# Two-chunk stretches for the expert weights of a hybrid decoder step, with both expert results fetched together

## The chip, the core and the metric

The kernel runs on one core of a Trainium2 chip. The metric is the device time of one execution, in microseconds (us). The engines are named as in the profile: PE is the matrix engine (PEld its weight loads), DVE the vector engine, ACT the activation engine, POOL the GpSimd engine, SP the engine that only issues transfers. They run at the same time and wait for each other through semaphores.

## What is computed

One inference step of a two-layer decoder for 256 prompt tokens and 8 sample tokens, 264 rows in all. Layer 0 (gated delta rule, cross-attention, dense feed-forward) and the mixer of layer 1 are the same before and after. The change is in the last part, the mixture of experts of layer 1 and the closing layer norm:

```
def moe_swiglu(x, w_router, w_gu, w_down):
    logits = jnp.einsum('btd,de->bte', x, w_router).astype(jnp.float32)
    top_val, top_idx = lax.top_k(logits, TOP_K)          # TOP_K = 2 of N_EXP = 8
    gates = jax.nn.softmax(top_val, axis=-1)
    combine = jnp.einsum('btk,btke->bte', gates, one_hot(top_idx, N_EXP))
    for e in range(N_EXP):
        y = y + combine[..., e:e + 1] * swiglu(x, w_gu[e], w_down[e])
...
x = layer_norm(ALPHA * x + f, ln2_g[i], ln2_b[i])
```

`swiglu` is `(silu(x @ gate) * (x @ up)) @ down` with D_MODEL = 1024 and D_FF = 3584. One expert has 42 MB of fp32 weights (28 for gate and up, 14 for down).

## The kernel before

**The units.** Weights come from HBM in units of 1 MB (128 partitions by 2048 fp32 values, `UNIT`), 42 for each expert. SP issues one transfer for each into one of six half slots (`half_slots`, `HALVES`). ACT copies a landed unit, rounded, into the first part of one of three buffers (`split_w`, `SPLITS`; the function is `unit_hi`), and DVE writes the remainder, the unit less its rounded copy, into the second part (`unit_lo`). PE multiplies with both: the function `three` adds rounded by rounded, remainder of the activations by rounded weights, and rounded activations by remainder. So a unit is 12 matmuls with 512 columns. PE then counts up `units_used`, which lets ACT refill that buffer. `unit_hi` and `unit_lo` of a unit u run when unit u-3 is used; SP issues unit u when unit u-6 is split.

**The order of an expert.** The hidden width of 3584 is cut into seven chunks of 512 columns (`NG`, `FC`). The list `ORDER` takes, chunk by chunk, gate and up in two units each (halves of the rows, 512 columns wide, so pieces of 2 KB in HBM), and then the two down units of the chunk before. Gate of chunk c sums into PSUM bank c%2, up into bank 2+c%2, the result of the expert into banks 6 and 7. Around them stand small steps:

- after the second gate unit ACT applies silu (`hsil`, line 1054), after the second up unit DVE makes the product (`hgu`, which counts up `h_ready`);
- PE transposes a chunk of the product (`transpose_h`, line 1662) after the next chunk's second gate unit, and ACT and DVE split the transpose (`hidden_T`, into `split_he`);
- gate of chunk c waits until the product of chunk c-2 is there, since it overwrites the bank that silu of chunk c-2 read.

**From one expert to the next.** Ahead of the last two down units PE transposes the last chunk of the product and the rows of the next expert (`gather`); their split (`split_xe`) is done by ACT and DVE after the first unit of the next expert. ACT copies the expert's result to SBUF (`copy_y`) and SP stores it in a table in HBM (`y_sent`). Experts 0 to 6 are a loop, expert 7 stands by itself and has its result added from PSUM.

**The picks.** Each token has two rows in that table, its first and its second expert. POOL fetches the rows of the first pick into `x1r` (indirect transfers, line 775); DVE multiplies them by the gate and adds them into `acc` (`add_pick(0)`, line 1574), at the 30th unit of expert 7. Only then does POOL fetch the second pick into the same buffer, and DVE adds it at the 36th unit.

**The tail.** The 264 rows of `acc` are two tiles of 128 rows and one of 8. The order is (2, 0, 1), so the 8-row tile comes first. DVE computes statistics, ACT the root, DVE scales and shifts (lines 1643 to 1646). For the 8-row tile DVE does only one operation; POOL does the multiplication by `ln2_g` and the addition of `ln2_b` (lines 780 and 781). ACT issues the three output transfers.

Of the kernel before, what the change touches and what calls it, by code (L numbers as in the profile page):

```python
# [23 lines left out]
ALU = mybir.AluOpType  # L24
# [3 lines left out]
P = 128  # L28
D = 1024
# [213 lines left out]

LN_PARTS = {(0, 0): 0, (0, 1): KT // 2, "v": KT, (1, 0): KT + GB // 2}
# [6 lines left out]
def hybrid_step(nc, a, out):  # L251
# [4 lines left out]
    with ExitStack() as ctx:  # L256
# [153 lines left out]
        hgu = place(2, FC, base=y0 + 2 * FC)  # L410
        sel = place_r("sel", 3, P, base=arena0 + 8192)
# [110 lines left out]
        def _(sp):  # L522
# [15 lines left out]
            def load_unit(u, w_gu, w_down, half, by_rows):  # L538
# [5 lines left out]
                if by_rows:  # L544
                    w = w[i * rows // 2:(i + 1) * rows // 2, c0:c0 + cols]
                else:
                    w = w[:, c0 + i * cols // 2:c0 + (i + 1) * cols // 2]
                k = UNIT // (cols if by_rows else cols // 2)
# [6 lines left out]
            for u in range(UNITS):  # L555
# [5 lines left out]
                load_unit(u, a["ffn_w_gu"][0], a["ffn_w_down"][0], half, False)  # L561
            mixer_slabs(1)

            def expert_unit(e, t, u):
                if t is not None:

                    sp.wait_ge(sig("unit_split"), t * UNITS + (UNITS + u - HALVES + 1))
                load_unit(u, a["moe_w_gu"][0][bass.ds(e, 1)][0], a["moe_w_down"][0][bass.ds(e, 1)][0], EXPERT_HALVES[u % HALVES], True)
# [54 lines left out]
        def _(pool):  # L623
# [157 lines left out]
            step(pool.tensor_tensor(s_row, s_row, ln_bc[0:NS, 1, :], ALU.add))  # L781
            pool.sem_inc(sig("fin_s_ready"), 1)
# [3 lines left out]
        def _(act):  # L786
# [259 lines left out]
            def expert(t):  # L1046

                for u in range(SPLITS, UNITS):
                    kind, c, i = ORDER[u - SPLITS]
# [1181 lines left out]
```

## Time and profile before

| | us |
|---|---|
| median of 3 runs | 1897.54 |
| lowest and highest | 1895.24, 1901.89 |
| profiled execution, its own time | 1893.81 |
| span of its trace, first to last instruction | 1892.0 |
| PE busy in it | 1753.8 |
| DVE, ACT, POOL busy in it | 1247.4, 965.7, 119.9 |

The experts take the second half: the first matmul of expert 0 starts 883.29 us after the start of the span, and the last matmul with weights ends near 1864 us. A timeline row gives the start, the time, the engine, the line of the kernel, the operation, the tiles (written, then read), the count of merged instructions, and in brackets how long the engine had been idle before and what released it. DVE and ACT are pipelined a little, so that two instructions in a row start closer to each other than one of them lasts.

### The profile page before, as it was taken

What the parts mean: (1) busy time and instruction counts of PE and PEld (TensorE: products, weight loads), DVE (VectorE), ACT (ScalarE), POOL (GpSimd) and SP (SyncE); (2) the same over time, 40 slices, a digit from 0 to 9 for tenths busy, and PEclk for the clock granted to TensorE, in tenths of its full rate; (3) what the DMA queues carried; (4) which work ended last, traced back from release to release, by engine and by line L of the source; (5) the groups of instructions that cost most, each with busy time, mean ns of one, the idle gap of its engine ahead of it and who ended that gap; (6) DMA issues with size and microseconds to landing.
All of it is one profiled execution on the core that took longest, in us unless ns stands there. A gap on an engine that the chain in (4) does not pass through costs nothing.

```text
span 1892.0 us, 23579 instructions
## 1 busy us (share of the span) xinstructions
PE 1753.8 (93%) x8937; PEld 1469.7 (78%) x8938; DVE 1247.4 (66%) x1132; ACT 965.7 (51%) x847; POOL 119.9 (6%) x115
## 2 busy tenths in 40 slices
PE   7999898769999898989999999999999999999984
PEld 6866778569999866667887888878878788787873
DVE  3462445456665503124888888888888888888886
ACT  1342012143333213114777777777777777777762
POOL 4000252000000000002000000000000000000121
PEclk9998588889999999686999999999999999999997
DMA  8532011158877353024999999999999999999990
GB/s 278 180 135 99 1 35 33 53 200 302 291 265 215 131 175 134 1 90 159 384 377 355 392 356 374 384 352 394 377 357 387 342 396 375 355 386 356 389 355 24
DMA packets 217429, 484.52 MB, mean 256 GB/s; under 512 B 7600, under 2 KB 38475, under 8 KB 217315
## 3 DMA queue, kind: packets, MB, share of 16 engines
q1 hardware_dynamic: 205648, 439.99, 64.4%
q0 software_dynamic: 10880, 41.36, 6.3%
q10 hardware_dynamic: 830, 2.21, 0.3%
q8 instruction: 47, 0.77, 0.2%
q14 instruction: 24, 0.20, 0.0%
HBM read 452.43 MB, written 31.24 MB: 256 GB/s over the span
## 4 chain that ended last, share of the span: by engine, by line
PE 69%; DVE 7%; ACT 3%; issue 2%; DMA 0%; POOL 0%; DVEq 0%; ACTq 0%
PE ps L1665 67%; DVE split_w L1103 3%; PE ps L1662 2%; ACT split_w L1020 1%; DVE sb L1103 1%; DVE sb L1349 1%; DMA sb<-y_sent_rows,rowidx 0%; POOL sb L775 0%; ACT sb L940 0%; PE ps L1813 0%; DVE sb L1574 0%; DVE split_he L1103 0%; DVE sb L1374 0%; ACT sb L1054 0%; DVE sb L1645 0%
## 5 line engine op out<-in xcount | busy, mean ns | idle before, releaser
L1103 DVE TENSOR_TENSOR split_w<-half_slots,split_w 128x2048 fp32r<-128x2048 f32 x378 | 859.6, 2289 | 211.3 <-ACT split_w L1020 131.0
L1020 ACT ACTIVATE split_w<-half_slots 128x2048 fp32r<-128x2048 f32 x336 | 643.1, 1919 | 171.8 <-PE ps L1665 171.8
L1665 PE MATMUL ps<-split_w,split_xe 128*128 128x512 f32 x2688 | 642.5, 395 | 9.4 <-DVE split_w L1103 9.4
L1665 PEld LDWEIGHTS ps<-split_w,split_xe 128*128 128x128 f32 x2688 | 501.7, 189 | 122.7 <-DVE split_w L1103 19.6
L1665 PE MATMUL ps<-sb 128*128 128x264 f32 (+11 forms) x2228 | 480.2, 378 | 53.0 <-DVEq L1351 10.7
L1665 PEld LDWEIGHTS ps<-sb 128*128 128x128 f32 (+4 forms) x2228 | 389.7, 220 | 140.5 <-issue 56.6
L1665 PE MATMUL ps<-split_w,split_he 128*128 128x512 f32 x1344 | 314.9, 390 | 9.6 <-DVE split_he L1103 9.6
L1665 PEld LDWEIGHTS ps<-split_w,split_he 128*128 128x128 f32 x1344 | 251.7, 188 | 63.5 <-DVE split_w L1103 9.4
L1665 PE MATMUL ps<-x_hi,split_w 128*128 128x264 f32 x896 | 164.7, 286 | 13.4 <-DVE split_w L1103 13.4
L1665 PEld LDWEIGHTS ps<-x_hi,split_w 128*128 128x128 f32 x896 | 140.0, 191 | 13.8 <-DVE split_w L1103 13.8
L963 ACT ACTIVATE split_w<-half_slots 128x2048 fp32r<-128x2048 f32 x42 | 80.2, 1913 | 94.0 <-PE ps L1665 94.0
L1665 PE MATMUL ps<-x_lo,split_w 128*128 128x264 f32 x448 | 127.7, 285 | 0.0
L1103 DVE TENSOR_TENSOR sb<-sb,ps 128x384 f32<-128x384 f32 (+2 forms) x172 | 94.4, 567 | 44.8 <-PE ps L1665 40.0
L1662 PE MATMUL ps<-sb 128*128 128x128 f32 (+5 forms) x582 | 90.0, 297 | 27.1 <-DVEq L1203 7.0
L1662 PEld LDWEIGHTS ps<-sb 128*128 128x128 f32 (+5 forms) x582 | 74.6, 152 | 47.3 <-issue 18.8
L1665 PEld LDWEIGHTS ps<-x_lo,split_w 128*128 128x128 f32 x448 | 84.9, 189 | 0.0
L1665 PE MATMUL ps<-split_h,split_w 128*128 128x264 f32 x672 | 83.2, 285 | 0.0
L1665 PEld LDWEIGHTS ps<-split_h,split_w 128*128 128x128 f32 x672 | 82.7, 188 | 0.0
L775 POOL DMA_INDIRECT sb<-y_sent_rows,rowidx x6 | 16.6, 2764 | 929.0 <-DMA y_sent_rows<-sb 872.0
L935 ACT ACTIVATE sb<-sb 128x528 f32<-128x528 f32 x12 | 7.5, 643 | 131.3 <-DVE sb L1368 131.3
L1054 ACT ACTIVATE sb<-ps 128x512 f32<-128x512 f32 x56 | 33.6, 600 | 53.8 <-PE ps L1665 53.7
L909 ACT ACTIVATE sb<-ps 128x384 f32<-128x384 f32 x24 | 11.6, 491 | 70.5 <-PE ps L1665 50.2
(219 smaller groups left out, 655.8 us busy)
## 6 DMA issues: line engine op xcount, KB each, us to landing
half_slots<-in_moe_w_gu SPq DMA_DIRECT2D x224, 1024.0 KB, 7.5
half_slots<-in_moe_w_down SPq DMA_DIRECT2D x112, 1024.0 KB, 7.4
half_slots<-in_ffn_w_gu SPq DMA_DIRECT2D x28, 1024.0 KB, 6.3
half_slots<-in_ffn_w_down SPq DMA_DIRECT2D x14, 1024.0 KB, 6.4
sb<-in_a_w_in SPq DMA_DIRECT2D x6, 2048.0 KB, 15.0
sb<-in_w_out SPq DMA_DIRECT2D x4, 2048.0 KB, 8.4
x_sent_rows<-sb POOLq DMA_DIRECT2D x4, 2048.0 KB, 11.7
y_sent_rows<-sb POOLq DMA_DIRECT2D x4, 2048.0 KB, 11.8
```

Source lines behind the costliest of these rows:

```text
L775: pool.indirect_dma_start(x1r[r, t, :], None, y_sent, where).then_inc(sig(f"y_back{pick}"), 16)
L909: free(act.activation(pair(Y, i), src, ACT.Copy), "Y", n, s, i)
L935: act.activation(sq[:, k, :], yT[:, k, :], ACT.Square).then_inc(sig("ln_squared"), 1)
L963: act.activation(split_w[:, u % SPLITS, 0, :], halves[half], ACT.Copy).then_inc(sig("unit_hi"), 1)
L1020: act.activation(split_w[:, u % SPLITS, 0, :], halves[half], ACT.Copy).then_inc(sig("unit_hi"), 1)
L1054: act.activation(hsil[:, c % 2, :], ps[:, c % 2, :], ACT.Silu).then_inc(sig("silu_ready"), 1)
L1103: return dve.tensor_tensor(o, x0, x1, op)
L1349: step(dve.reciprocal(sq[:, part, :], sq[:, part, :]))
L1662: return pe.transpose(o, i, ident[0:n, 0:n])
L1665: return pe.matmul(o, l, r, start=start, stop=stop)
```

## The change

It has three parts.

1. **Stretches.** The experts (not the dense layer) use a list of their own, `EXPERT_ORDER`. Chunks go in pairs: stretches of 1024, 1024, 1024 and 512 columns (`WIDE`). In a stretch come all gate units, then all up units, then all down units of the stretch before. A unit of gate or up is now 256 rows by 1024 columns, so pieces of 4 KB, and PE works on both chunks in it. Silu, products and transposes of both chunks stand together. Gate of stretch s waits for both products of stretch s-1, because both stretches use the same banks. The transposes for the next expert move to behind the unit ("down", 2, 0), those of the last chunk to behind ("down", 2, 1), and `gathered_hi` and `gathered_lo` move with them.
2. **Picks.** The second pick has a buffer of its own (`picked[1]`), and POOL fetches both without the wait in between.
3. **Tail.** The order of the tiles is (0, 1, 2) everywhere, and DVE finishes the 8-row tile as it does the others; POOL's two operations are gone.

```
+WIDE = [2, 2, 2, 1]
+def expert_order():
+    order = []
+    for s, w in enumerate(WIDE):
+        order += [("gate", s, i) for i in range(2 * w)] + [("up", s, i) for i in range(2 * w)]
+        if s:
+            order += [("down", s - 1, i) for i in range(2 * WIDE[s - 1])]
+    return order + [("down", len(WIDE) - 1, i) for i in range(2 * WIDE[-1])]
...
+        picked = [x1r, place(3, D, base=arena0 + 9600)]
...
             for pick in range(2):
-                if pick:
-                    pool.wait_ge(sig("pick_added"), 3)
                 for t in range(3):
...
-                    pool.indirect_dma_start(x1r[r, t, :], None, y_sent, where).then_inc(sig(f"y_back{pick}"), 16)
-            s_row = acc[0:NS, TT, :]
-            pool.wait_ge(sig("ln_bc_landed"), 32)
-            pool.wait_ge(sig("s_scaled"), 1)
-            step(pool.tensor_tensor(s_row, s_row, ln_bc[0:NS, 0, :], ALU.mult))
-            step(pool.tensor_tensor(s_row, s_row, ln_bc[0:NS, 1, :], ALU.add))
-            pool.sem_inc(sig("fin_s_ready"), 1)
+                    pool.indirect_dma_start(picked[pick][r, t, :], None, y_sent, where).then_inc(sig(f"y_back{pick}"), 16)
...
ACT, in expert():
-                    if (kind, i) == ("gate", 1):
+                    if (kind, i) == ("gate", 2 * WIDE[s] - 1):
                         act.wait_ge(sig("units_used"), t * UNITS + (UNITS + u - SPLITS + 1))
-                        act.wait_ge(sig("h_ready"), t * NG + (c - 2 + NG + 1))
-                        act.activation(hsil[:, c % 2, :], ps[:, c % 2, :], ACT.Silu).then_inc(sig("silu_ready"), 1)
-                        if c:
-                            hidden_T(t, c - 1)
+                        act.wait_ge(sig("h_ready"), t * NG + (NG + 2 * s))
+                        for c in range(2 * s, 2 * s + WIDE[s]):
+                            act.activation(hsil[:, c % 2, :], ps[:, c % 2, :], ACT.Silu).then_inc(sig("silu_ready"), 1)
+                    if (kind, i) == ("gate", 1) and s:
+                        for c in (2 * s - 2, 2 * s - 1):
+                            hidden_T(t, c)
+                    if (kind, s, i) == ("down", 2, 0) and following is not None:
+                        gathered_hi(following)
+                    if (kind, s, i) == ("down", 2, 1):
+                        hidden_T(t, NG - 1)
                     unit_hi(t, u)
-                hidden_T(t, NG - 1)
...
DVE, in expert():
-                    if (kind, i) == ("up", 1):
+                    if (kind, i) == ("up", 2 * WIDE[s] - 1):
...
+                        for c in range(2 * s, 2 * s + WIDE[s]):
+                            dve.wait_ge(sig("silu_ready"), t * NG + (c + 1))
+                            tt_(hgu[:, c % 2, :], hsil[:, c % 2, :], ps[:, 2 + c % 2, :], ALU.mult).then_inc(sig("h_ready"), 1)
...
PE, in expert():
                     if kind == "gate" and i == 0:
-                        pe.wait_ge(sig("h_ready"), t * NG + (NG + c - 1))
+                        pe.wait_ge(sig("h_ready"), t * NG + (NG + 2 * s))
...
DVE, tail:
-                if t == TT:
-                    dve.tensor_scalar(rows[t], rows[t], mv[r, t, 0:1], rs3[r, t:t + 1], ALU.subtract, ALU.mult).then_inc(sig("s_scaled"), 1)
-                else:
-                    step(dve.scalar_tensor_tensor(rows[t], rows[t], mv[r, t, 0:1], ln_bc[r, 0, :], ALU.subtract, ALU.mult))
-                    dve.scalar_tensor_tensor(rows[t], rows[t], rs3[r, t:t + 1], ln_bc[r, 1, :], ALU.mult, ALU.add).then_inc(sig("fin_ready"), 1)
+                step(dve.scalar_tensor_tensor(rows[t], rows[t], mv[r, t, 0:1], ln_bc[r, 0, :], ALU.subtract, ALU.mult))
+                dve.scalar_tensor_tensor(rows[t], rows[t], rs3[r, t:t + 1], ln_bc[r, 1, :], ALU.mult, ALU.add).then_inc(sig("fin_ready"), 1)
```

**DVE, in the loop over the experts, around the first product of an expert, before.** `split_w` is the remainder of a unit, `sb<-sb,ps` is the product of silu and up.

```order
L1103 TENSOR_TENSOR split_w<-half_slots,split_w 128x2048 [waits unit_hi]
L1589 ISA
L1103 TENSOR_TENSOR sb<-sb,ps 128x512 [waits units_used,silu_ready]
L1524 REGISTER_ALU
L1103 TENSOR_TENSOR split_w<-half_slots,split_w 128x2048 [waits unit_hi]
```

The same place in the changed kernel:

```order
L1122 TENSOR_TENSOR split_w<-half_slots,split_w 128x2048 [waits unit_hi]
L1613 ISA [waits units_used]
L1122 TENSOR_TENSOR sb<-sb,ps 128x512 [waits silu_ready]
L1613 REGISTER_ALU
L1122 TENSOR_TENSOR sb<-sb,ps 128x512 [waits silu_ready]
L1543 REGISTER_ALU
L1122 TENSOR_TENSOR split_w<-half_slots,split_w 128x2048 [waits unit_hi]
```

Two products stand together where one stood, behind the eighth unit (up) of the expert instead of the fourth. The next unit of PE is gate of the second stretch, which waits for both of them.

**PE, in the same loop, around the last transposes of an expert, before.** `sb<-` with 128x128 are the transposes: four of the product's last chunk, then eight of the next expert's rows.

```order
L1665 MATMUL ps<-split_w,split_he 128x512 [waits unit_split]
L1665 MATMUL ps<-split_w,split_he 128x512 x11
L2120 REGISTER_ALU
L1662 MATMUL ps<-sb 128x128 [waits h_ready]
L1662 MATMUL ps<-sb 128x128 x3
L2112 REGISTER_ALU
L1662 MATMUL ps<-sb 128x128 [waits xe_landed]
L1662 MATMUL ps<-sb 128x128 x7
L2169 REGISTER_ALU [waits hT_ready]
L1665 MATMUL ps<-split_w,split_he 128x512 [waits unit_split]
```

The same place in the changed kernel:

```order
L1681 MATMUL ps<-sb 128x128 [waits xe_landed]
L1681 MATMUL ps<-sb 128x128 x7
L2183 REGISTER_ALU
L1684 MATMUL ps<-split_w,split_he 128x512 [waits unit_split]
L1684 MATMUL ps<-split_w,split_he 128x512 x11
L2139 REGISTER_ALU
L1681 MATMUL ps<-sb 128x128 [waits h_ready]
L1681 MATMUL ps<-sb 128x128 x3
L2183 REGISTER_ALU
L1684 MATMUL ps<-split_w,split_he 128x512 [waits unit_split]
```

The eight transposes come one unit ahead of the four, and between the four and the wait for their split (`hT_ready`) now lie two down units.

**DVE, at the end of the program, where it scales and shifts the tiles, before:**

```order
L1643 TENSOR_SCALAR sb<-sb 8x1024 [waits dve_step]
L1641 RECIPROCAL sb<-sb 128x1 [waits fin_root]
L1645 SCALAR_TENSOR_TENSOR sb<-sb 128x1024 [waits dve_step]
L1646 SCALAR_TENSOR_TENSOR sb<-sb 128x1024 [waits dve_step]
```

The last tile there in the changed kernel:

```order
L1663 RECIPROCAL sb<-sb 8x1 [waits fin_root]
L1664 SCALAR_TENSOR_TENSOR sb<-sb 8x1024 [waits dve_step]
L1665 SCALAR_TENSOR_TENSOR sb<-sb 8x1024 [waits dve_step]
```

The 8-row tile moved from the first place to the last and has two operations on DVE in place of one.

## Rows read from the trace of the kernel before

**Rows 1.** Busy time in a stretch, expert 2: us, each engine (count), PE clock, DMA share, GB/s.

```profile
1142.43:1263.59 121.16, 119.61 (x540) 97.93 (x541) 104.50 (x59) 91.66 (x62) 0.00 (x0) 1.00 1.01 375
```

**Rows 2.** Who waited for whom, 900 to 1850 us: us in total, times, longest.

```profile
ACT split_w L1020 <- PE ps L1665: 170.7, 239, 1.6
...
PE ps L1665 <- DVE split_he L1103: 7.8, 7, 1.1
```

**Rows 3.** The chain of work that ended last, inside expert 2: start, us, what.

```profile
1148.68 16.37 PE ps L1665 x72
1165.06 0.44 PE ps L1662 x4
```

**Rows 4.** Timeline inside expert 7, undisturbed, 1759 to 1765 us.

```profile
1759.37 0.68 DVE L1103 TENSOR_TENSOR sb<-sb,ps 128x512 f32<-128x512 f32 x1
1759.97 4.49 DVE L1103 TENSOR_TENSOR split_w<-half_slots,split_w 128x2048 fp32r<-128x2048 f32 x2
...
1762.69 8.32 PE L1665 MATMUL ps<-split_w,split_xe 128*128 128x512 f32 x36
1762.89 1.92 ACT L1020 ACTIVATE split_w<-half_slots 128x2048 fp32r<-128x2048 f32 x1 [0.80 <-PE ps L1665]
1764.84 2.29 DVE L1103 TENSOR_TENSOR split_w<-half_slots,split_w 128x2048 fp32r<-128x2048 f32 x1 [0.39 <-ACT split_w L1020]
```

**Rows 5.** Timeline where expert 1 ends and expert 2 starts.

```profile
1122.18 5.72 PE L1665 MATMUL ps<-split_w,split_he 128*128 128x512 f32 x24 [1.10 <-DVE split_he L1103]
...
1136.35 1.28 ACT L1054 ACT_TABLE_LOAD   x1 [0.47 <-PE ps L1665]
...
1136.45 5.74 PE L1665 MATMUL ps<-split_w,split_xe 128*128 128x512 f32 x24 [0.21 <-DVE split_w L1103]
1137.64 0.60 ACT L1054 ACTIVATE sb<-ps 128x512 f32<-128x512 f32 x1
1138.14 3.71 ACT L1020 ACTIVATE split_w<-half_slots 128x2048 fp32r<-128x2048 f32 x2
...
1142.43 5.82 PE L1665 MATMUL ps<-split_w,split_xe 128*128 128x512 f32 x24 [0.24 <-DVE split_w L1103]
```

**Rows 6.** The first is PE's timeline in layer 0; the others, columns as Rows 1.

```profile
334.08 1.40 PE L1665 MATMUL ps<-sb 128*128 128x264 f32 x4 [2.74 <-ACT sb L925]
```

```profile
334.90:338.20 3.30, 3.30 (x9) 2.55 (x8) 2.22 (x2) 2.29 (x6) 0.00 (x0) 0.50 0.17 50
1840.20:1847.00 6.80, 4.80 (x11) 3.80 (x12) 6.35 (x3) 0.00 (x0) 0.00 (x0) 0.50 0.18 72
```

**Rows 7.** Timeline of expert 7 where the picks are added.

```profile
1814.80 3.66 DVE L1574 SCALAR_TENSOR_TENSOR sb<-sb 128x1024 f32<-128x1024 f32 x3
...
1820.71 3.02 PE L1665 MATMUL ps<-split_w,split_xe 128*128 128x512 f32 x12 [2.02 <-DVE split_w L1103]
...
1836.28 3.67 DVE L1574 SCALAR_TENSOR_TENSOR sb<-sb 128x1024 f32<-128x1024 f32 x3 [2.29 <-DMA sb<-y_sent_rows,rowidx]
...
1842.20 5.22 PE L1665 MATMUL ps<-split_w,split_xe 128*128 128x512 f32 x12 [4.38 <-DVE split_w L1103]
```

```profile
1858.33 5.78 PE L1665 MATMUL ps<-split_w,split_he 128*128 128x512 f32 x24 [1.84 <-DVE split_he L1103]
```

**Rows 8.** Timeline of the tail, DVE at work on the three tiles.

```profile
1878.05 0.80 DVE L1643 TENSOR_SCALAR sb<-sb 8x1024 f32<-8x1024 f32 x1
...
1878.96 3.46 DVE L1645 SCALAR_TENSOR_TENSOR sb<-sb 128x1024 f32<-128x1024 f32 x1
...
1882.45 3.24 DVE L1646 SCALAR_TENSOR_TENSOR sb<-sb 128x1024 f32<-128x1024 f32 x1
...
1885.81 1.28 DVE L1645 SCALAR_TENSOR_TENSOR sb<-sb 128x1024 f32<-128x1024 f32 x1
```

**Rows 9.** DMA issues of the experts: count, KB each, median us from issue to landing.

```profile
half_slots<-in_moe_w_gu SPq DMA_DIRECT2D x224, 1024.0 KB, 7.5
half_slots<-in_moe_w_down SPq DMA_DIRECT2D x112, 1024.0 KB, 7.4
```

More of the change, by code:

```diff
@@ L536, in last_use, with load_expert_unit, load_unit @@
                 return max(n for what, (n, sl, _, _) in slab_of.items() if what[1] == lay and sl == slot) + 1
-            def load_unit(u, w_gu, w_down, half, by_rows):
+            def load_expert_unit(u, w_gu, w_down, half):
+                kind, s, i = EXPERT_ORDER[u]
+                cols = WIDE[s] * FC
+                if kind == "down":
+                    w = w_down[2 * s * FC + 2 * P * i:2 * s * FC + 2 * P * (i + 1), :]
+                    cols = D
+                else:
+                    k = UNIT // cols
+                    c0 = 2 * s * FC + (FF if kind == "up" else 0)
+                    w = w_gu[k * P * i:k * P * (i + 1), c0:c0 + cols]
+                sp.dma_start(as_slab(halves[half], UNIT // cols, cols), w.rearrange("(k p) n -> p k n", p=P)).then_inc(half_landed[half], 16)
+            def load_unit(u, w_gu, w_down, half):
                 kind, c, i = ORDER[u]
@@ L1084, in _ @@
                             y_hi(t)
-            for n, tt in enumerate((2, 0, 1)):
+            for n, tt in enumerate((0, 1, 2)):
                 np_ = P if tt < 2 else NS
@@ L1573, in add_pick, with expert @@
                     r = slice(0, P if t < TT else NS)
-                    dve.scalar_tensor_tensor(acc[r, t, :], x1r[r, t, :], g[r, t:t + 1], acc[r, t, :], ALU.mult, ALU.add).then_inc(sig("pick_added"), 1)
-            def expert(t, last=False):
+                    dve.scalar_tensor_tensor(acc[r, t, :], picked[pick][r, t, :], g[r, t:t + 1], acc[r, t, :], ALU.mult, ALU.add).then_inc(sig("pick_added"), 1)
+            def expert(t, last=False, following=None):
                 for u in range(SPLITS, UNITS):
-                    kind, c, i = ORDER[u - SPLITS]
+                    kind, s, i = EXPERT_ORDER[u - SPLITS]
                     if last and u == 2 * SPLITS:
@@ L1630, in _ @@
             rows = [acc[0:P if t < TT else NS, t, :] for t in range(3)]
-            for t in (2, 0, 1):
+            for t in range(3):
                 r = slice(0, P if t < TT else NS)
@@ L2137, in scatter @@
                     cols = slice(512 * half, 512 * half + 512)
-                    for tt in (2, 0, 1):
+                    for tt in range(3):
                         m = P if tt < TT else NS
@@ L2172, in expert @@
                         for q in range(2):
-                            x = [split_he[:, c % 2, s, 2 * i + q, :] for s in range(2)]
+                            f = 2 * i + q
+                            x = [split_he[:, f // 4, v, f % 4, :] for v in range(2)]
                             for half in range(2):
                                 c0 = q * D + 512 * half
-                                ins = three(ps[:, 6 + half, :], x, [w[:, s, c0:c0 + 512] for s in range(2)], c == 0 and i == 0 and q == 0, c == NG - 1 and i == 1 and q == 1)
+                                ins = three(ps[:, 6 + half, :], x, [w[:, v, c0:c0 + 512] for v in range(2)], u == EXPERT_ORDER.index(("down", 0, 0)) and q == 0, u == UNITS - 1 and q == 1)
                     else:
-                        b = c % 2 + (2 if kind == "up" else 0)
-                        for k in range(4):
-                            x = [split_xe[:, s, 4 * i + k, :] for s in range(2)]
-                            ins = three(ps[:, b, :], x, [w[:, s, k * FC:(k + 1) * FC] for s in range(2)], i == 0 and k == 0, i == 1 and k == 3)
-                    ins.then_inc(sig("units_used"), 1)
-                    if kind == "gate" and i == 1 and c:
-                        transpose_h(t, c - 1)
+                        cols = WIDE[s] * FC
+                        n_k = UNIT // cols
+                        for q in range(n_k):
+                            k = n_k * i + q
+                            x = [split_xe[:, v, k, :] for v in range(2)]
+                            for half in range(WIDE[s]):
+                                c0 = q * cols + FC * half
+                                ins = three(ps[:, half + (2 if kind == "up" else 0), :], x, [w[:, v, c0:c0 + FC] for v in range(2)], k == 0, k == KT - 1)
+                    ins.then_inc(sig("units_used"), 1)
+                    if (kind, i) == ("gate", 1) and s:
+                        for c in (2 * s - 2, 2 * s - 1):
+                            transpose_h(t, c)
+                    if (kind, s, i) == ("down", 2, 0) and following:
+                        gather(t + 1)
+                    if (kind, s, i) == ("down", 2, 1):
+                        transpose_h(t, NG - 1)
             with pe.Fori(0, NE - 1) as e:
```

60 lines of the change are left out of this document (26 added, 34 removed).

## The prediction

> **What bounds the kernel now.** I read four views in this order: the busy times in a window that holds exactly one expert, the list of waits over the experts, the chain of work that ended last inside an expert, and the timelines of the places where that chain leaves PE. In the window PE is busy 119.61 of 121.16 us and DVE 104.50, at full granted clock [rows 1]. The long waits are ACT waiting for PE to give a buffer back: 170.7 us, 239 times [rows 2]; no row of that list is a wait of ACT or DVE for a landing of weights. So the reader is to see that the experts are bound by PE, that the pair ACT and DVE feeds it with little to spare, and that time is lost only where the feed comes late.
>
> The chain inside an expert is 72 matmuls in 16.37 us and four transposes in 0.44 [rows 3]. A unit (12 matmuls) is thus 2.73 us, and a chunk of six units 16.81. Without any wait an expert is 7 x 16.81 plus the next expert's eight transposes (0.88), that is 118.5 us. The measured 121.16 [rows 1] holds 2.6 us of waiting: 1.10 at its end, where PE waits for the split of the last transposes [rows 5], as it does seven times [rows 2], and 1.5 at its start, around ACT's two table loads of 1.28 us and the first silu; PE's short idles of 0.21 and 0.24 [rows 5] are what the trace shows of that.
>
> **How far the feed runs ahead.** ACT starts on a unit 0.20 us after PE has finished the unit three before it (1762.69 to 1762.89), takes 1.92, DVE starts 0.03 later and takes 2.29 [rows 4]. With 0.06 until PE may go on that is 4.50 us, against the two units, 5.46, for which PE has other work. The spare is 0.96 us, once for each unit. A lone extra of 0.5 to 0.6 on ACT or DVE fits into it; a pair of them uses it up. That is the point on which this change turns: it does not add work, it puts the extras in pairs.
>
> **The change part by part.**
>
> Matmuls, transposes, splits and bytes stay the same in number, so PE's 118.5 us per expert stay.
>
> (a) End of an expert. Two down units now lie between the last transposes and the wait for their split, and the next expert's rows are split earlier. The 1.10 us goes: -1.1. What is late next there is the ordinary feed, with its spare of 0.96, so nothing.
>
> (b) Start of an expert. The first table load and its small wait stay. The second one now stands with two silus (0.50 from a silu to the next instruction [rows 5]) ahead of a unit: 0.20 + 1.28 + 2 x 0.50 + 1.92 + 0.03 + 2.29 + 0.06 = 6.78, against 5.46, so PE waits 1.3 us, and with the first load's 0.4 and a slower start of PE behind each wait (24 matmuls take 5.74 and 5.82 there [rows 5]; undisturbed, 36 take 8.32 [rows 4], which is 0.14 over the chain's rate, so 24 would take 5.60) about 2.0. Before it was 1.5: +0.5.
>
> (c) The new wait. In the first stretch there are no down units between the last up unit and gate of the second stretch. Gate waits for both products, and DVE makes them only after the remainder of the unit that stands ahead of them in its queue. From the end of PE's seventh unit: 0.20 + 1.92 (ACT) + 0.03 + 2.20 (DVE; its two units in 4.49 start 2.20 apart) + 0.60 (first product, start to next start) + 0.68 (second) + 0.06 = 5.69 us [rows 4]. PE has one unit, 2.73, to fill it: it waits 2.96, and with the slow start 3.1. Behind DVE's two products stands the remainder of the unit two further on; PE's idle time covers that. In the second and third stretch four down units lie between, and the wait costs nothing. +3.1 in each expert.
>
> (d) Silus, products and splits of transposes in pairs elsewhere: 0.20 + 1.00 + 1.92 + 0.03 + 2.29 + 0.06 = 5.50 against 5.46, six times or so per expert; +0.1, at most +0.3 each if my spacings are short.
>
> Sum for one expert of the loop: -1.1 + 0.5 + 3.1 + 0.1 = +2.6, seven times +18.2. Expert 7 has no table load and no next expert: +3.1.
>
> (e) Picks. Before, PE waited 2.02 at the first addition (3.66 us on DVE), 4.38 at the second, of which DVE itself had waited 2.29 for the fetch, and 1.84 at the last split: 8.2 [rows 7]. Now both fetches land long before; the second addition costs as the first did, 2.0; the first stands next to two products and costs about 1.0 more, 3.0; the last split is hidden but for 0.2. That is 5.2: -3.0. POOL's fetches hold up nobody.
>
> (f) Tail. DVE had 0.80 + 3.46 + 3.24 + 1.28 + 1.28 on the tiles; the two long ones ran beside POOL, the short one is the same instruction without it, and the fifth, not shown, takes as long [rows 8]. Now it has six of 1.28, if eight rows cost what 128 do: 7.7 in place of 10.1, -2.4.
>
> (g) The clock. After PE's wait of 4.38 us the granted clock was 0.5 from 1840.2 to 1847.0, and 12 matmuls took 5.22 in place of 2.73: 2.5 lost [rows 6, 7]. After an idle time of 2.74 us in layer 0 it was 0.5 too, for 3.3 us [rows 6]; after 2.02 in expert 7 there was no such loss (12 matmuls behind it in 3.02 [rows 7]). The new wait of 2.96 us is nearer to the 2.74, but it starts from a denser PE. I take it that the clock falls in 6 of 8 experts, each time for 3.3 us or so at half speed, 1.7 lost: +10.2. Both ends: none, 0; all eight at 2.5, +20. At the first pick the fall of before comes again, 1.7 for 2.5: -0.8.
>
> Sum: 18.2 + 3.1 - 3.0 - 2.4 - 0.8 + 10.2 = +25.3. The profiled execution took 1893.8 us (span 1892.0 and 1.8 around it), which gives 1919.1. It was 3.7 below the median of 1897.5; against the median the forecast is 1922.8, say **1923**.
>
> The pieces of 4 KB I cost at nothing: gate and up units in pieces of 2 KB land 7.5 us after issue, down units, which already have 4 KB, after 7.4 [rows 9], and no one waits for either [rows 2]. Unit u is issued when u-6 is split and wanted when u-3 is used, some 11 us later.
>
> **The rivals.**
>
> *The clock does not fall* (or 2.96 is too short for it): 1923 - 10.2 = 1913. For it speaks only the 2.02; against it the 2.74.
>
> *The clock falls every time and for longer*, as after the 4.38: +9.8, so 1933. For it: the fall at 1840 lasted 6.8 us; against it, that idle time was half as long again.
>
> *The transfers set the pace, and PE's waits are hidden under them.* The DMA share is 1.01 and the rate 375 GB/s in the expert [rows 1]. If the queues were what ends the 121.16 us, the new waits would cost nothing as long as they stay under that time, and (e), (f) and (g) would remain: 1897.5 - 3.0 - 2.4 - 0.8 = 1891, faster. It decides if an expert's transfers need more than the 124 us that (a) to (c) make. Against it: the rate is that at which PE takes the units, ACT waits for PE and not for a landing, and a chunk runs at exactly 72 matmuls plus transposes. The Trainium skill, "DMA: Bandwidth & Descriptors", section "Where 436 GB/s comes from", puts the binding limit of HBM to SBUF at about 358 GB/s for a core; by it the 44.0 MB of an expert take 123 us, an estimate, more than the 121.16 us they do take. The trace disagrees with the rule: 375 GB/s over a whole expert [rows 1].
>
> *The product wait is hidden after all*, because DVE gets its order or its lead in a way that I do not see. Then only (a), (b), (d), (e), (f) and (g) are left: 1897.5 - 7 x 0.5 - 6.2 = 1888, faster. It decides if the two products are ready less than 0.5 us after the last up unit. DVE's order leaves it no such lead: the remainder ahead of the products cannot begin before PE's seventh unit has ended and ACT has rounded it, and that alone is 4.4 of the 5.69 us; so I give it little.
>
> **How the numbers follow.** Forecast as above, 1915 to 1930: 0.60. No fall of the clock: 0.15. Longer falls: 0.17. Transfers set the pace: 0.04. Hidden product wait: 0.04. The range takes in the first three with the bounds of (c) and (d), 0.5 us less or 0.9 more in each expert: 1908 to 1938. What a measurement of this kernel tells from no change is about 0.3%, 5.7 us. Slower than that: 0.91; within: 0.04; faster: 0.05.
>
> **What the profile after would show.** PE idle about 3 us once in each expert, released by DVE's product, between the 8th and the 9th unit; 1.3 us between the 6th and the 7th, released by the remainder of a unit; nothing released by `split_he` at the end of an expert. A period of about 123.8 us where the clock stays at 1.00 and 125.5 where it has a piece at 0.50. Two fetches of POOL that follow each other, and 2 to 3 us of PE idle at each addition. Six instructions of 1.28 us in the tail. I am wrong if the ninth unit starts right behind the eighth, or if ACT waits for landings.

## The result: 1922.45 us, and where the profile shows it

The changed kernel takes 1922.45 us in the median of 5 runs (1921.4 to 1934.0), the kernel before 1897.54 (1894.52 to 1901.89, 5 runs). The ratio is 1.015, with an interval of 1.0131 to 1.0169: slower, by 24.9 us. The forecast was 1923.

The profiled execution is the one of 1934.0 us, 11.5 above the median, and its span is 40.1 us longer than that of before (1932.1 and 1892.0). A comparison of the two traces must first set aside what the change can't have made. PE starts on the first expert at 891.50; before, at 883.29:

```profile
883.29 10.58 PE L1665 MATMUL ps<-split_w,split_xe 128*128 128x512 f32 x36
```

```profile
891.50 10.59 PE L1684 MATMUL ps<-split_w,split_xe 128*128 128x512 f32 x36
```

So 8.2 us of the 40.1 arise in layers that the change does not touch. In that stretch PE ran the same instructions, but was busy for 799.5 us in place of 789.6, at a mean granted clock of 0.88 in place of 0.89. Two of the kernels below have the experts of the changed kernel and start on them at 882.67 and 882.57, so it was this execution and not the change. The remaining 31.9 us are the change's, as this pair of executions shows it. The trace of the kernel with pieces of 2 KB, described below, has 31.7 in their place. Here is PE's timeline of the changed kernel at the first stretch of each expert (start, duration, engine, line, instruction, count, and in brackets the idle time ahead of it and who ended it; in the last row the profile names nobody, and "issue" stands there):

```profile
920.73 8.61 PE L1684 MATMUL ps<-split_w,split_xe 128*128 128x512 f32 x24 [2.89 <-DVE sb L1122]
1047.90 5.73 PE L1684 MATMUL ps<-split_w,split_xe 128*128 128x512 f32 x24 [2.89 <-DVE sb L1122]
1172.12 7.38 PE L1684 MATMUL ps<-split_w,split_xe 128*128 128x512 f32 x24 [2.89 <-DVE sb L1122]
1297.97 7.36 PE L1684 MATMUL ps<-split_w,split_xe 128*128 128x512 f32 x24 [2.88 <-DVE sb L1122]
1423.87 7.37 PE L1684 MATMUL ps<-split_w,split_xe 128*128 128x512 f32 x24 [2.89 <-DVE sb L1122]
1549.80 5.75 PE L1684 MATMUL ps<-split_w,split_xe 128*128 128x512 f32 x24 [2.89 <-DVE sb L1122]
1674.06 7.35 PE L1684 MATMUL ps<-split_w,split_xe 128*128 128x512 f32 x24 [2.89 <-DVE sb L1122]
1799.14 7.34 PE L1684 MATMUL ps<-split_w,split_xe 128*128 128x512 f32 x24 [2.86 <-issue]
```

Two things are in these eight rows. The bracket is the new wait for both products, 2.89 us, once in each expert. And the duration of the 24 matmuls behind it has two values and one stray: 5.73 and 5.75 in experts 1 and 5, 7.34 to 7.38 in five others, and 8.61 in expert 0. The difference is PE's clock. In windows (columns as in [rows 1]) an expert at full clock takes 124.22 or 124.26 us, one with a fall 125.9, and a stretch behind the wait shows the lower level:

```profile
1045.32:1169.54 124.22, 119.93 (x540) 97.84 (x540) 104.35 (x59) 91.30 (x62) 0.00 (x0) 1.00 0.98 362
1169.54:1295.40 125.86, 121.57 (x540) 99.01 (x540) 104.35 (x59) 91.30 (x62) 0.00 (x0) 0.99 0.97 359
```

```profile
1172.70:1176.00 3.30, 3.30 (x9) 2.60 (x8) 1.49 (x1) 0.00 (x0) 0.00 (x0) 0.50 1.03 411
```

Against the 121.16 us of [rows 1] that is 3.06 for an expert without a fall, and 1.65 more with one.

The timeline around the wait shows the chain that the prediction set up:

```profile
1153.80 8.46 PE L1684 MATMUL ps<-split_w,split_xe 128*128 128x512 f32 x36 [0.17 <-DVE split_w L1122]
1156.92 1.28 ACT L1073 ACT_TABLE_LOAD   x1 [1.34 <-PE ps L1684]
1158.22 1.09 ACT L1073 ACTIVATE sb<-ps 128x512 f32<-128x512 f32 x2
...
1163.49 5.74 PE L1684 MATMUL ps<-split_w,split_xe 128*128 128x512 f32 x24 [1.23 <-DVE split_w L1122]
...
1166.55 1.92 ACT L1039 ACTIVATE split_w<-half_slots 128x2048 fp32r<-128x2048 f32 x1 [1.84 <-PE ps L1684]
1168.50 2.29 DVE L1122 TENSOR_TENSOR split_w<-half_slots,split_w 128x2048 fp32r<-128x2048 f32 x1 [0.66 <-ACT split_w L1039]
...
1170.71 1.28 DVE L1122 TENSOR_TENSOR sb<-sb,ps 128x512 f32<-128x512 f32 x2
```

ACT begins the rounding at 1166.55, DVE makes the remainder of that unit at 1168.50, then the two products at 1170.71, and PE goes on at 1172.12. The table load with two silus behind it costs PE 1.23 us of waiting (at 1163.49). At the end of an expert the wait for the last split of [rows 5] is gone: behind the last four transposes 48 matmuls follow at once, and the next expert's behind them.

```profile
1133.74 0.60 PE L1681 MATMUL ps<-sb 128*128 128x128 f32 x4
1134.09 11.15 PE L1684 MATMUL ps<-split_w,split_he 128*128 128x512 f32 x48
1145.09 5.15 PE L1684 MATMUL ps<-split_w,split_xe 128*128 128x512 f32 x22
```

The two additions of the picks and the last two tiles of the tail:

```profile
1859.09 3.66 DVE L1593 SCALAR_TENSOR_TENSOR sb<-sb 128x1024 f32<-128x1024 f32 x3
...
1866.20 8.60 PE L1684 MATMUL ps<-split_w,split_he 128*128 128x512 f32 x24 [3.15 <-DVE split_w L1122]
...
1881.72 3.66 DVE L1593 SCALAR_TENSOR_TENSOR sb<-sb 128x1024 f32<-128x1024 f32 x3
...
1888.92 7.30 PE L1684 MATMUL ps<-split_w,split_he 128*128 128x512 f32 x24 [2.31 <-DVE split_w L1122]
```

```profile
1925.91 1.28 DVE L1665 SCALAR_TENSOR_TENSOR sb<-sb 128x1024 f32<-128x1024 f32 x1
...
1928.60 1.27 DVE L1665 SCALAR_TENSOR_TENSOR sb<-sb 8x1024 f32<-8x1024 f32 x1
```

The second addition no longer waits for its fetch, and the tail's six instructions all take 1.27 or 1.28, the 8-row ones too. But 24 matmuls behind the picks take 8.60 and 7.30 in place of 5.6: the clock fell twice, where before it fell once [rows 6, 7].

### The profile page after: what moved, and what is told of

It reads as the page before. It is cut to its first block, busy times and chain, and to the rows that moved or that the text cites. A ratio compares the mean times of both kernels' runs of the same rounds, so it can differ in the third digit from the quotient of the medians.

```text
span 1932.1 us, 23501 instructions
## 1 busy us (share of the span) xinstructions
PE 1779.6 (92%) x8937; PEld 1486.3 (77%) x8938; DVE 1245.0 (64%) x1133; ACT 962.1 (50%) x847; POOL 106.8 (6%) x113
## 4 chain that ended last, share of the span: by engine, by line
PE 68%; DVE 6%; ACT 5%; issue 2%; ACTq 0%; DVEq 0%
PE ps L1684 66%; ACT split_w L1039 3%; DVE split_w L1122 2%; PE ps L1681 2%; DVE sb L1122 1%; DVE sb L1368 1%; ACT sb L959 0%; PE ps L1832 0%; ACT L1039 0%; ACT sb L1073 0%; DVE sb L1593 0%; DVE sb L1393 0%; DVE sb L1656 0%; DVE sb L1664 0%; DVE sb L1665 0%
## 5 line engine op out<-in xcount | busy, mean ns | idle before, releaser
L1684 PEld LDWEIGHTS ps<-split_w,split_xe 128*128 128x128 f32 x2688 | 508.5, 191 | 155.8 <-issue 26.6
L1684 PE MATMUL ps<-sb 128*128 128x264 f32 (+11 forms) x2228 | 487.7, 381 | 51.9 <-DVEq L1370 10.5
L1684 PEld LDWEIGHTS ps<-sb 128*128 128x128 f32 (+4 forms) x2228 | 395.6, 223 | 141.1 <-issue 58.2
L801 POOL DMA_INDIRECT sb<-y_sent_rows,rowidx x6 | 9.2, 1537 | 906.7 <-DMA y_sent_rows<-sb 905.2
L1044 ACT ACTIVATE split_he<-ps 128x512 fp32r<-128x512 f32 x56 | 30.9, 598 | 27.6 <-PE ps L1681 27.6
```

What stands on the lines that cost most here:

```text
L801: pool.indirect_dma_start(picked[pick][r, t, :], None, y_sent, where).then_inc(sig(f"y_back{pick}"), 16)
L1044: act.activation(split_he[:, c % 2, 0].rearrange("p f s -> p (f s)"), ps[:, 4 + c % 2, :], ACT.Copy).then_inc(sig("hT_hi"), 1)
L1684: return pe.matmul(o, l, r, start=start, stop=stop)
```

## The experiments

Three came from taking the change apart, two changed one thing in the new order of units (the wait of gate, the size of the pieces), three put its useful parts into the old order, and two asked what the clock costs. Each is quoted with what was expected of it; "..." in an edit stands for lines left out. One execution of each kernel was profiled, and its first expert starts at 881.6 to 888.8 us, so gains "in the traces" are taken from that start to the end of the span. The kernel before, run beside them, had medians of 1897.09, 1898.16 and 1895.12 us in the three groups of runs.

**The tail alone**, in the kernel before: the fused instructions for all three tiles on DVE.

```diff
-                if t == TT:
-                    dve.tensor_scalar(rows[t], rows[t], mv[r, t, 0:1], rs3[r, t:t + 1], ALU.subtract, ALU.mult).then_inc(sig("s_scaled"), 1)
...
+                step(dve.scalar_tensor_tensor(rows[t], rows[t], mv[r, t, 0:1], ln_bc[r, 0, :], ALU.subtract, ALU.mult))
+                dve.scalar_tensor_tensor(rows[t], rows[t], rs3[r, t:t + 1], ln_bc[r, 1, :], ALU.mult, ALU.add).then_inc(sig("fin_ready"), 1)
...
```

> The kernel before with part 3 of the change alone: tile order (0, 1, 2), the 8-row tile finished on the vector engine, nothing on POOL. My theory: the vector engine's scale and shift take six instructions of 1.28 us (7.7) in place of 0.80 + 3.46 + 3.24 + 1.28 + 1.28 (10.1), because two of those were slowed by POOL's multiplication and addition beside them, so -2.4 us, ratio 0.9987. Rival: the two long ones are long because of their operands and not because of POOL (then the first tile still takes about 3.4 + 3.2 and the tail gets 1.8 us longer). Decided on the durations in the tail.

1892.02 us, ratio 0.9978 (0.9962 to 0.9994). All six instructions take 1.28 us, the one that took 3.46 beside POOL [rows 8] among them:

```profile
1877.81 1.28 DVE L1632 SCALAR_TENSOR_TENSOR sb<-sb 128x1024 f32<-128x1024 f32 x1
```

The mechanism holds, and the rival (long because of their operands) is out. The median's 5 us are more than the 2.4 expected, but the interval reaches from 1 to 7, so it doesn't tell them apart; in the traces it is 3.1.

**The picks alone**, in the kernel before.

```diff
+        picked = [x1r, place(3, D, base=arena0 + 9600)]
...
-                if pick:
-                    pool.wait_ge(sig("pick_added"), 3)
...
-                    pool.indirect_dma_start(x1r[r, t, :], None, y_sent, where).then_inc(sig(f"y_back{pick}"), 16)
+                    pool.indirect_dma_start(picked[pick][r, t, :], None, y_sent, where).then_inc(sig(f"y_back{pick}"), 16)
...
```

> The kernel before with part 2 alone: both picks fetched at once. Theory: PE's wait of 4.38 us at the second addition becomes about 2.0 like the first, and the clock no longer falls there (2.5 us), so -4.9 us, ratio 0.9974. Rival: the second fetch is late because POOL's indirect transfers are slow beside the vector engine (one took 7.17 us), and the wait stays.

1894.1 us, ratio 0.9979 (0.996 to 0.9998). PE's second wait went from 4.38 to 1.98, as expected:

```profile
1823.11 4.37 PE L1664 MATMUL ps<-split_w,split_xe 128*128 128x512 f32 x12 [2.02 <-DVE split_w L1102]
...
1843.79 4.51 PE L1664 MATMUL ps<-split_w,split_xe 128*128 128x512 f32 x12 [1.98 <-DVE split_w L1102]
```

The durations are the new thing: 12 matmuls took 4.37 and 4.51 where before, after the same 2.02, they took 3.02 [rows 7]. A wait of 2.0 us can bring the clock down too, or not. With the transposes behind them 1.6 us was lost each time, and that eats most of the gain: in the traces 0.5 us is left of the 4.9 expected. The median is 3.0 lower, with an interval from 0.4 to 7.6.

**The stretches alone**: the changed kernel with the picks and the tail as they were.

```diff
+                if pick:
+                    pool.wait_ge(sig("pick_added"), 3)
...
-                    pool.indirect_dma_start(picked[pick][r, t, :], None, y_sent, where).then_inc(sig(f"y_back{pick}"), 16)
+                    pool.indirect_dma_start(x1r[r, t, :], None, y_sent, where).then_inc(sig(f"y_back{pick}"), 16)
...
-            for t in range(3):
+            for t in (2, 0, 1):
```

> The changed kernel with parts 2 and 3 undone, so the stretches alone. Theory: it carries all the loss: eight waits of 2.9 us for the products, five or six falls of the clock of 1.65 us each, 1.24 us at the silus, less 1.1 at the end of an expert; the changed kernel plus 5 to 8 us, so 1928 to 1932, ratio about 1.017 to 1.019. Rival: parts 2 and 3 lose something as well, then this one is no slower than the changed kernel (ratio 1.013 or less).

1934.58 us (1928.32 to 1935.75), ratio 1.0201 (1.0178 to 1.0224), a little above the 1.017 to 1.019 expected. The wait of 2.89 is there as in the changed kernel, and PE waits 5.0 at the second pick. So the whole loss is in the order of the units, and the other two parts give some of it back: 12.1 us by the medians, 3.3 in the traces.

**Gate waits for what it overwrites.** Gate's banks were last read by the silus, up's by the products. Gate of the later stretches waits for the silus, and up for the products.

```diff
-                    if kind == "gate" and i == 0:
-
+                    if kind == "gate" and i == 0 and s:
+                        pe.wait_ge(sig("silu_ready"), t * NG + 2 * s)
+                    if kind == "up" and i == 0:
                         pe.wait_ge(sig("h_ready"), t * NG + (NG + 2 * s))
```

> The changed kernel with one wait moved: PE's gate of a stretch waits for the two silus of the stretch before (which read the banks that gate overwrites), and only up, whose banks the products read, waits for the products. Theory: the 2.9 us of idle time between the 8th and 9th unit goes, in each of eight experts, and with it the falls of the clock: period of an expert 124.2 - 3.0 = 121.2 us and no 125.9, in all 8 x 3.0 + 6 x 1.65 = -34 us against the changed kernel: about 1889, ratio to the kernel before 0.995. Rival: the pairs of silus and products cost feed elsewhere, and PE waits for a weight remainder one or two units later; then the period stays above 122.5 and the kernel slower than before.

1886.93 us, ratio 0.9957 (0.9935 to 0.9978): 35.5 us less than the changed kernel and less than before. After the one idle time at the silus, 48 matmuls run on without a break, over the place where the wait of 2.89 was, and an expert takes 121.14 us at full clock:

```profile
1144.48 11.22 PE L1684 MATMUL ps<-split_w,split_xe 128*128 128x512 f32 x48 [1.24 <-DVE split_w L1122]
```

```profile
1139.20:1260.34 121.14, 119.71 (x541) 97.92 (x540) 104.26 (x58) 91.35 (x62) 0.00 (x0) 1.00 1.00 373
```

That is the 124.22 of the changed kernel less 3.08, and falls of the clock behind that wait are gone with it. The loss of the change is this wait, with what follows from it; it is a wait that the buffers do not ask for. ACT now waits for landings, for down units 4.5 us in 4 times, which no row of before shows. The faster kernels below do so too: 5.4 us in 7 times with the end of the expert alone, 9.5 in 10 with the picks and the tail added, 5.9 in 5 with one table load. At 120 us for an expert the transfers begin to come late in places.

**Pieces of 2 KB** in the changed kernel's order of units. PE's order inside a unit follows, and it waits for the second half of the expert's rows one unit earlier.

```diff
-                    k = UNIT // cols
-                    c0 = 2 * s * FC + (FF if kind == "up" else 0)
+                    c0 = (2 * s + i // 2) * FC + (FF if kind == "up" else 0)
+                    w = w_gu[4 * P * (i % 2):4 * P * (i % 2 + 1), c0:c0 + FC]
+                    cols = FC
...
```

> The changed kernel with pieces of 2 KB again: in a stretch a unit of gate or up is 512 rows by 512 columns, the first two units for the first chunk, the last two for the second; order of gate, up and down, waits and small steps as in the changed kernel. Theory: nobody waits for a landing, so the size of the pieces is worth nothing, ratio to before 1.013 to 1.017 as the changed kernel. Rival: the queues are near their limit (the share was 1.01 before), and with the old pieces the kernel is slower than the changed one by 5 us or more.

1923.75 us, ratio 1.0135 (1.0111 to 1.0159): the changed kernel's time. A gate or up unit lands 7.5 us after its issue here and 7.4 with 4 KB, and the wait is 2.89 in both. At this pace of the experts no difference shows between the sizes.

**The end of the expert alone**, in the kernel before: the last transposes and the next expert's rows go behind earlier down units.

```diff
-                    if kind == "down" and i == 0 and c == NG - 1:
-                        transpose_h(t, c)
...
+                    if (kind, c, i) == ("down", NG - 2, 0):
+                        transpose_h(t, NG - 1)
+                    if (kind, c, i) == ("down", NG - 2, 1) and following:
+                        gather(t + 1)
```

> The kernel before with one piece of the change alone: the last transposes of an expert stand behind the first of chunk 5's two down units and the next expert's behind the second, so that one down unit and eight transposes lie between the last transposes and the wait for their split. Theory: the wait of 1.10 us at the end of an expert goes (period 121.16 to 120.05) and the 1.8 in expert 7, so -9.6 us in all, ratio 0.995. Rival: PE now waits for the product (0.1 to 0.6 us) ahead of the transposes or for a late weight remainder behind them, and most of the 1.10 comes back.

1884.7 us, ratio 0.9932 (0.9914 to 0.9951). An expert takes 120.17 us against 121.16, and PE waits for `split_he` nowhere in the loop. This is term (a), the good part of the change's new order, and it doesn't need the stretches. The 13.5 us between the medians (interval 9 to 16) are more than the 9.6 expected; the traces give 8.6, so the rows support the expectation and not the larger number.

**The same with the picks and the tail.** The edits are those of the three kernels above.

> All that is good in the change without the stretches: the kernel before with the transposes of e6, both picks at once and the new tail. Theory: the gains add, -9.6 - 2.5 to 4.9 - 3, so about 1881, ratio 0.991 to 0.992. Rival: the waits at the picks swallow a part of them, as DVE is late there anyway; then 0.994.

1882.83 us, ratio 0.9917 (0.99 to 0.9933). The expectation was 1881. PE waits 2.43 and 2.00 at the picks with a fall of the clock after both, so the picks add little to the kernel before it. Two things that both help need not add up where the same clock stands behind them. Against the kernel of the fourth experiment, which has the stretches with the wait put right besides, it is 4 us faster by the medians, and an expert takes 120.17 us against 121.14: even without the new wait the stretches gain nothing, and PE waits 1.24 us at the two silus, where it waits about 0.2 without them.

**Matmuls in the wait.** If the clock falls because PE is idle, work without any use in the idle time must keep it up. The changed kernel multiplies the identity by itself into a free bank 22 times ahead of the wait.

```diff
+                    if (kind, s, i) == ("gate", 1, 0):
+                        for _ in range(22):
+                            mm(ps[:, 5, 0:P], ident, ident, True, True)
```

> The changed kernel with 22 small matmuls of constants (128 columns, about 2.4 us, into a free bank) ahead of PE's wait for the products of the first stretch: the wait stays, PE is not idle in it. Theory: the clock fell because PE was idle, so it falls no more there, and every expert takes the 124.2 us that experts 1 and 5 took, none 125.9: about -10 us against the changed kernel, ratio to before about 1.008 to 1.010. Rival: the falls have another cause, and the time stays at 1.013 or more.

1930.34 us, ratio 1.0163 (1.0146 to 1.018): the total was missed, and by the time alone the rival (1.013 or more) would stand. The rows decide against it. The 22 matmuls of 32-bit operands run as 44, and from the first of them to the next useful one it is 4.83 us in place of 3.05, but nothing is lost behind them, 5.70 for 24 in each expert:

```profile
1166.96 5.07 PE L1684 MATMUL ps<-sb 128*128 128x128 f32 x44
...
1171.79 5.70 PE L1684 MATMUL ps<-split_w,split_xe 128*128 128x512 f32 x24
```

Eight times 1.8 us too much is 14.2, as much as the missing falls give back: in the traces this kernel takes 1040.4 us from its first expert on, the changed one 1040.6. The medians lie 7.9 apart; the profiled execution starts its first expert at 888.78, so part of that is in earlier layers.

**Half as many**, 11, with the same edit:

> e8_filled with half the filler: 11 small matmuls, 2.4 us, since the 22 of e8 took 4.8 (two passes each) and lengthened every expert by 2 us while they kept the clock up. Now the filler ends before the products are there. Theory: no falls of the clock at that place and the period of 124.2 us in all experts, so about 1912 to 1914, ratio to before 1.008. Rival: a short rest of idle time (0.5 us) is enough, or the half-filled wait is too thin, and the clock falls in some experts all the same: 1.011 or more.

1912.01 us, ratio 1.0086 (1.0067 to 1.0105), as expected. The rows are

```profile
1158.66 2.62 PE L1684 MATMUL ps<-sb 128*128 128x128 f32 x22
...
1161.71 5.73 PE L1684 MATMUL ps<-split_w,split_xe 128*128 128x512 f32 x24 [0.43 <-DVE sb L1122]
```

```profile
1161.71:1285.95 124.24, 122.38 (x563) 100.51 (x563) 104.35 (x59) 91.30 (x61) 0.00 (x0) 1.00 0.99 365
```

and all eight experts have 5.73 to 5.75 behind the wait. From the first useless matmul to the next useful one it is 3.05 us, what the wait costs in the changed kernel; so the path is the same, only PE is not idle. The period too is that of the changed kernel's experts without a fall (124.22). That idle time of PE brings the clock down is thus shown, and not only argued. Its price is known less well: between 1922.45 and 1912.01 lie 10.4 us, by the ratios of the two groups of runs (1.015 and 1.0086) 12, with some 5 us of interval either way. In the traces it is 14.1, and the rows account for it: 1.65 five times and 2.9 once behind the product wait, 11.1, and 2.9 at the picks, where the clock fell for a shorter time at the first and not at the second. The rest of the 35.5 us that the fourth experiment took away is the wait itself: 8 times 3.08 is 24.6.

**One table load per expert**, on top of the kernel with the end, the picks and the tail: a silu of one element at the head of ACT's loop, so that the load stands where ACT has time.

```diff
             with act.Fori(0, NE - 1) as e:
+                act.activation(place(1, base=arena0 + 9596)[0:1, :], eps_ln[0:1, :], ACT.Silu)
                 expert(e)
```

> e7_chunks_all with a silu of one element at the head of the loop over the experts, so that ACT loads one table for each expert in place of two (1.28 us each). Theory: the waits of PE at the start of an expert (1.5 us in all) come from the two loads, and the second one's share of about 0.5 to 0.8 us goes in seven experts: 4 to 5 us less than e7, about 1878, ratio 0.989. Rival: the one-element instruction and its load take the place of both, later feed waits stay, and nothing is gained.

1876.26 us (1873.75 to 1877.87), ratio 0.9893 (0.9873 to 0.9914), as expected and the fastest of all. An expert takes 119.62 us (120.17 before this edit); PE's idle time at the first silu is 0.28. Seven times 0.55 is 3.9 of the 6.6 us; in its trace PE waits 2.01 and 2.00 at the picks and the clock falls after neither, which is worth another 3 and is not the work of this edit:

```profile
1128.96 1.91 ACT L1012 ACTIVATE split_w<-half_slots 128x2048 fp32r<-128x2048 f32 x1
1130.89 1.28 ACT L1058 ACT_TABLE_LOAD   x1
1132.18 0.20 ACT L1058 ACTIVATE sb<-sb 1x1 f32<-1x1 f32 x1
...
1136.57 11.22 PE L1654 MATMUL ps<-split_w,split_xe 128*128 128x512 f32 x48 [0.28 <-DVE split_w L1094]
```

```profile
1136.57:1256.19 119.62, 119.30 (x540) 97.93 (x540) 104.75 (x59) 90.59 (x62) 0.00 (x0) 1.00 1.03 377
```

PE is busy 119.30 of 119.62 us: there is next to nothing left to gain from waits inside the loop.

## Why the prediction was right, step by step

**(a) End of the expert, -1.1.** Right: the wait for `split_he` is gone, and alone it was worth 0.99 us per expert (the end alone).

**(b) Start of the expert, +0.5.** The wait is right (1.3 forecast, 1.23 measured), the difference too small. The period without a fall grew by 3.06 where the sum had 2.6, and the other terms of that sum are met; what is left for (b) and (d) is about 1.0. The rows of both traces show it: before, PE idles 0.21 and 0.24 there [rows 5], now 0.17 and 1.23, which is 0.95 more. What was wrong is the 1.5 for before, a remainder and not a row: its idle times come to 0.45 only, and the rest was put there because nothing else was left of the 2.6. Seven times 0.46 is 3.2 us.

**(c) The new wait, 2.96 idle and 3.1 in all.** Right: 2.89 in eight experts, and its removal gives 3.08. The sum over the queue (ACT's rounding, DVE's remainder, two products, less one unit on PE) is a way of pricing a wait that the trace of before does not contain. Its point was to ask what stands ahead of the product in DVE's queue.

**(d) Pairs elsewhere, +0.1.** No new idle time shows in PE's timeline; what it costs is inside the 3.06.

**(e) Picks, -3.0.** The idle times came as forecast: 3.15, 2.31 and none, 5.5 in all for 8.2 before. The gain did not. Behind them 24 matmuls took 8.60 and 7.30, so the clock cost 3.0 and 1.7, against 2.5 before. In the two traces the last expert, from its first matmul to the return of its rows, takes 136.1 us and before 131.9; without the wait and its fall (3.1 and 1.7) that is 0.6 gained, where (e) and the 0.8 of (g) promised 3.8. The step that failed is the sentence that a fall comes at the first pick alone: it also came after the 2.31, and the first was longer than the 1.7 set for it.

**(f) Tail, -2.4.** Right: six of 1.28. From the return of the last rows to the end of the span it is 3.4 less in these traces, 2.4 of which are these instructions.

**(g) The clock, 6 of 8 at 1.7.** Right, in number (all but experts 1 and 5), in size (1.65 us in five of them) and nearly in sum (11.1 in the trace, 10 to 12 by the medians of the filled wait; 10.2 forecast). In expert 0 the fall was twice as long, 2.9 us. That it would be six was half a guess between two ends: the price was known from rows, the frequency was not.

**The sum.** Prediction +25.3, medians +24.9. In the two profiled executions the part behind 883.29 and 891.50 grew by 31.9. From the first expert to the last it is 31.1 where the steps give 26.7 (seven times 0.46, and expert 0's longer fall); in the last expert 4.2 for 1.0 (the picks); at the end 3.4 gained for 2.4. The steps come to 25.3 where the two traces have 31.9, and the trace with pieces of 2 KB has 31.7. The forecast thus agrees better with the medians than with its own steps: with the steps at the size that the traces give them, the same sum would have said 1929. Why the medians lie only 24.9 apart stays open, since the other executions have no trace. The profile of before is of an execution 3.7 us under its median, and executions of one kernel lie up to 10 us apart here (1893.01 to 1903.33 in 20 of the kernel before). That the forecast meets the median within 1 us is luck; that the kernel is slower, and by which wait, is not.

The upper end of the range has a slip without effect: 1932.6 and 0.9 in each of eight experts make 1940, not 1938.

**The rivals.** No fall of the clock (1913): refuted as a description, and the half-filled wait, 1912.01, is close to what it would have been. Longer falls (1933): one in eight behind the new wait, and one at the first pick. Transfers set the pace (1891): the periods are longer than before at 359 and 362 GB/s, and the kernel without the wait runs at 373; ACT waits for no landing in the changed kernel's experts. Hidden product wait (1888): this is what the fourth experiment built, 1886.93; the price of that rival was right, its condition did not hold.

**Open.** Between the stretches alone and the whole change lie 12.1 us in the medians. The traces give 3.3 (the last expert 136.3 and 136.1, the end 26.5 and 23.1, less 0.3 ahead of them). The intervals are about 4 us wide on each side. The mean granted clock of each execution says where to look: of the stretches alone the profiled one, 1928.32 us, had 0.937, the three at 1934 to 1936 had 0.931 to 0.934; of the changed kernel the four at 1921 to 1924 had 0.937 to 0.940, the one of 1934.0 had 0.931. So the longer executions ran longer at the lower clock, but where it fell in those that were not profiled is not known. Nor was the fourth experiment joined with the last one.

## What to carry to other kernels

Before small steps are drawn together in pairs or waits moved, work out by how much the engines that feed the bound one run ahead of it per unit (here 0.96 us), and what stands ahead of the awaited instruction in its queue; a pair of extras and a unit's remainder were enough to make 2.9 us of idle time. Let an instruction wait for the last reader of what it overwrites and for no later one: here that alone was the difference between 1.5% slower than before and 0.4% faster. And count an idle time of PE of 2 us or more once as time and once more as a possible fall of its clock, with the odds of the table below.

## What the runs showed of the hardware

- Whether PE's granted clock falls after the same idle time differs. This is the count over all twelve traces, in the part with the experts, of idle times ahead of matmuls with weights:

| idle time of PE, us | times | clock fell after it |
|---|---|---|
| 1.80 to 1.84 | 3 | 0 |
| 1.98 to 2.02 | 8 | 3 |
| 2.31 to 2.43 | 6 | 3 |
| 2.86 to 2.89 | 24 | 17 |
| 3.15 | 6 | 6 |
| 4.38 to 5.00 | 4 | 4 |

- A fall to 0.50, the lower of the two levels (1.2 GHz for 2.4), cost 1.6 to 1.7 us in most places and 2.9 or 3.0 where it was long, as in expert 0 and at the first pick of the changed kernel.
- What keeps the clock up need not be useful: 22 passes over the identity in each expert, with 0.43 us of idle time behind them, removed every fall behind the product wait, 11.1 us by the rows. 44 passes, longer than the wait, cost as much as they saved.
- A 128x128 matmul of plain 32-bit operands runs as two instructions of 0.11 us: 22 of them show as x44.
- A table load takes 1.28 us. In the kernel with one load it starts 0.02 us after the end of the instruction before it (1128.96 and 1.91 make 1130.87; 1130.89), and the silu behind it 0.01 after its own end (1132.18). The Trainium skill, "ScalarE: Activation LUTs", section "What ACT_TABLE_LOAD costs", has 1283 ns for the load, with which the trace agrees, and adds a drain of about 1380 ns, which these rows do not show: they leave no room for it on either side of the load.
- The core's transfers ran at 373 to 377 GB/s over whole experts in the faster kernels, and at 411 in a stretch of 3.3 us of the changed one. The Trainium skill, "DMA: Bandwidth & Descriptors", section "Where 436 GB/s comes from", has about 358 GB/s as what binds; these rows are above it. The Trainium skill, "HBM Reference", section "Specifications (TRN2)", has a core that streams alone well above its share of about 358 GB/s; this kernel runs on one core, and its rows agree with that.
